# One level of fast matrix products, regrouped: narrower convolution products, a K-split output projection and a moved weight sum

## The edit

- Convolution: products 6 (E) and 3 and 5 (A) of kinds 0 and 1 are computed on 512 columns, one matmul per step of K; products 1, 7, 2 and 4 keep 514. The ScalarE copy of A is one of 512 columns.
- The sums of x for products 1, 6 and 7 are formed during the heads of the third group instead of after the heads; those for 3 and 4 come after the last spatial head instead of between heads, and TensorE waits for that of product 4 ahead of product 4.
- y lies in HBM with eight channels side by side per partition, so that a load takes 16 KB runs; the loads are split in five and one starts earlier.
- The first half of the output projection's first block goes in two rounds of eight K chunks over all eight token tiles, each round behind its own load. The sum of squares of y_a is taken behind this half instead of inside it.
- MLP down: the weight sum for product 1 is formed in the first half of its own unit instead of in the second half of the unit before (the first unit keeps its place).

```diff
@@ -109,7 +109,7 @@
-    y_d = nc.dram_tensor("y_d", [32, 128, TOK], BF16).ap()
+    y_d = nc.dram_tensor("y_d", [4, 128, 8 * TOK], BF16).ap()
@@ -224,8 +224,13 @@
+        y_dt = lambda c, k=1: y_d[c // 8][:, (c % 8) * TOK:(c % 8 + k) * TOK]
+
+
         CB = {"C": 0, "E": 2, "A": 4, "B": 6}
         wide = lambda s: pall[:, CB[s] * 512:CB[s] * 512 + 1024].rearrange("p (b c) -> p b c", c=512)[:, :, 0:257]
+
+        short = lambda q, s: q % 3 == 2 or s in "AE"
@@ -359,20 +364,21 @@
                     e.wait_ge(*act_in.at("ya", jp, f))
                     if jp > 0:
                         e.wait_ge(*ya_st[f].at(jp - 1))
-                    e.dma_start(out=y_d[16 + 2 * jp + f], in_=ys[jp % 2][f]).then_inc(*ya_st[f].on(jp))
+                    e.dma_start(out=y_dt(16 + 2 * jp + f), in_=ys[jp % 2][f]).then_inc(*ya_st[f].on(jp))
             def y_load(n, c, p, k):
-                e.dma_start(out=yT[:, p:p + k, :], in_=y_d[c:c + k].rearrange("c p t -> p c t")).then_inc(*y_in[n].on(0))
+                e.dma_start(out=view(AB, p * 2048, k * TOK, BF16), in_=y_dt(c, k)).then_inc(*y_in[n].on(0))
             for f in range(2):
                 e.wait_ge(*ya_st[f].at(6))
+            y_load(3, 25, 9, 5)
             e.wait_ge(*pe_in.at("m", 23, 1))
             y_load(0, 0, 0, 8)
-            y_load(3, 24, 8, 6)
             e.wait_ge(*pe_in.at("m", 23, 6))
             y_load(1, 8, 16, 8)
             e.wait_ge(*pe_in.at("m", 23, 7))
             y_load(2, 16, 24, 8)
+            y_load(4, 24, 8, 1)
             def xr_load(db):
                 e.dma_start(out=xr[db % 2],
@@ -747,7 +753,7 @@
-                    if q % 3 == 2:
+                    if short(q, s):
                         m = e.matmul(pst[b][:, 0:512], lhsT=l, rhs=cv_x(n, k, 2, HW), start=first and k == 0,
@@ -801,7 +807,6 @@
                     e.wait_ge(*dve_in.at("tb", 14, 1))
-                    e.wait_ge(*dve_in.at("gs", 4, 3))
                 else:
@@ -819,6 +824,8 @@
+                if q == 0:
+                    e.wait_ge(*dve_in.at("gs", 4, 3))
                 e.wait_ge(*dve_in.at("cb", q))
                 cv_mul(q, 4, "B", False, True)
@@ -839,11 +846,28 @@
+                    if db == 0 and half == 1:
+                        row = [None] * NT
+                        for z in range(2):
+                            e.wait_ge(*y_in[z].at(0))
+                            for t in range(NT):
+                                if z == 0:
+                                    row[t] = fresh(("o", 0, 1, t), dve_out, "o", 0, 1, t)
+                                m = mul(row[t], 0, 512, [(y_at(1, z * 8 + cc)[:, t * 128:(t + 1) * 128],
+                                                          ss[z][:, cc * 512:(cc + 1) * 512]) for cc in range(8)],
+                                        z == 0, z == 1)
+                                if z == 1:
+                                    m.then_inc(*pe_out.on("o", 0, 1, t))
+                        pe_out.also("tile", i)
+                        pe_out.also("tile", i + 1)
+                        i += 2
+                        continue
                     if db == 0:
-                        for n in ((0, 1) if half else (2, 3)):
+                        e.wait_ge(*dve_in.at("sqa", 7, 1))
+                        sums_by_token("ssa", dve_out, "ssa").then_inc(*pe_out.on("ssa"))
+                        for n in (2, 3, 4):
                             e.wait_ge(*y_in[n].at(0))
-                        if half == 0:
-                            e.wait_ge(*act_in.at("ya", 7, 1))
+                        e.wait_ge(*act_in.at("ya", 7, 1))
@@ -852,9 +876,6 @@
-                        if db == 0 and half == 1 and t == 2:
-                            e.wait_ge(*dve_in.at("sqa", 7, 1))
-                            sums_by_token("ssa", dve_out, "ssa").then_inc(*pe_out.on("ssa"))
@@ -1061,11 +1082,7 @@
-                if q % 3 == 2:
-                    copy(k5c[:, r], pst[CB["A"]]).then_inc(*act_in.on("k5", q))
-                else:
-                    copy(k5c[:, 2:257], pst[CB["A"]][:, 2:257])
-                    copy(k5c[:, 257:HW], pst[CB["A"] + 1][:, 0:257]).then_inc(*act_in.on("k5", q))
+                copy(k5c[:, 2:HW], pst[CB["A"]]).then_inc(*act_in.on("k5", q))
@@ -1350,13 +1367,13 @@
                             scale_u(hd - 4, p, sacc[8 + (hd - 4) * 2 + p])
                     spatial(hd - 4)
+                    if g == 2:
+                        for n in (1, 6, 7):
+                            x_quarters(n, hd - 8)
                     for p in range(2):
                         e.wait_ge(*pe_in.at("u", hd, p, "b"))
                         scale_u(hd, p, ps("u", hd, p, "b")[:])
             e.memset(k5c[:, 0:2], 0.0)
-            for n in (1, 6, 7):
-                for r in range(4):
-                    x_quarters(n, r)
             cw_landed(0)
             for n in (1, 2, 6, 5, 7):
@@ -1365,25 +1382,22 @@
             def recip(v, s, name):
                 e.reciprocal(out=v, in_=v).then_inc(*s.on(name))
 
-            for hd in (12, 13):
+            for hd in range(12, 16):
                 spatial(hd)
-            for r in range(4):
-                x_quarters(4, r)
-            for hd in (14, 15):
-                spatial(hd)
-            for r in range(4):
-                x_quarters(3, r)
+            for n in (3, 4):
+                for r in range(4):
+                    x_quarters(n, r)
             add(inv2, inv_bc, inv_bc, ALU.mult).then_inc(*dve_in.on("inv2"))
 
-            def result(q, s, lo, hi, o, src):
+            def result(q, s, n, src):
 
                 f, c = {"11": (0, 0), "12": (0, HW), "21": (1, 0), "22": (1, HW)}[s]
                 jp, kind = divmod(q, 3)
...
@@ -1413,7 +1427,7 @@
-                add(T(k22), P("E"), T(k1c)).then_inc(*dve_in.on("ca", q))
+                add(k22[:, 2:HW], pst[CB["E"]], k1c[:, 2:HW]).then_inc(*dve_in.on("ca", q))
@@ -1428,7 +1442,7 @@
-                add(T(k22), T(k22), T(kq), ALU.subtract).then_inc(*dve_in.on("cc", q))
+                add(k22[:, 2:HW], k22[:, 2:HW], kq[:, 2:HW], ALU.subtract).then_inc(*dve_in.on("cc", q))
@@ -1440,25 +1454,21 @@
-                    result(q, "12", 0, 512, None, pst[CB["A"]]).then_inc(*dve_in.on("o12", q))
-                else:
-                    result(q, "12", 0, 255, None, pst[CB["A"]][:, 2:257])
-                    result(q, "12", 255, 512, None, pst[CB["A"] + 1][:, 0:257]).then_inc(*dve_in.on("o12", q))
+                result(q, "12", 512, pst[CB["A"]]).then_inc(*dve_in.on("o12", q))
                 e.wait_ge(*dve_in.at("cc", q))
-                add(T(k22), P("A"), T(k22)).then_inc(*dve_in.on("oA", q))
+                add(k22[:, 2:HW], pst[CB["A"]], k22[:, 2:HW]).then_inc(*dve_in.on("oA", q))
                 e.wait_ge(*dve_in.at("oA", q))
-                result(q, "22", 0, 512, None, k22[:, 2:HW]).then_inc(*dve_in.on("o22", q))
+                result(q, "22", 512, k22[:, 2:HW]).then_inc(*dve_in.on("o22", q))
                 if nxt:
...
@@ -1532,7 +1542,7 @@
-                        if db == 0 and half == 1 and t == 2:
+                        if db == 0 and half == 0 and t == 0:
@@ -1762,9 +1772,11 @@
-                                steps = (1, 4, 7, 9, 11) if dl else (5, 7, 9, 11, 13)
+                                steps = (1, 4, 7, 11) if dl else (5, 7, 9, 13)
                                 if n_read in steps:
-                                    wd_sum(Q + 1, (6, 3, 1, 7, 4)[steps.index(n_read)])
+                                    wd_sum(Q + 1, (6, 3, 7, 4)[steps.index(n_read)])
+                            if half == 0 and Q > 0 and n_read == 4:
+                                wd_sum(Q, 1)
                             if half == 0 and 0 <= Q - NQ - 2 < 16:
```

More of the change, by code:

```diff
@@ L263, in build @@
         ya_st = [dma("ya_st%d" % i) for i in range(2)]
-        y_in = [dma("y_in%d" % i) for i in range(4)]
+        y_in = [dma("y_in%d" % i) for i in range(5)]
         hh_st = [dma("hh_st%d" % i) for i in range(2)]
@@ L353, in sync_engine @@
                     e.wait_ge(*act_in.at("yb", hd, h))
-                    e.dma_start(out=y_d[hd][:, h * 512:(h + 1) * 512], in_=yb[h]).then_inc(*yb_st[h].on(hd))
+                    e.dma_start(out=y_dt(hd)[:, h * 512:(h + 1) * 512], in_=yb[h]).then_inc(*yb_st[h].on(hd))
                 if hd + 2 < 16:
@@ L1321, in x_quarters @@
                                4: (XTv[:, s, 1, 0:HW], XTv[:, s, 1, 0:HW], XTv[:, s, 0, 0:HW], ALU.subtract)}[n]
-                if n in (1, 6, 7):
+                if n in (1, 7):
                     e.tensor_copy(out=o_edge(n)[:, s], in_=XTv[:, s, int(n == 7), 0:2])
@@ L1384, in result @@
                     return add(d, src, d, ALU.mult)
-                d = cS[f][:, c + lo:c + hi]
-                by = inv2[:, c + lo:c + hi] if kind == 0 else d
+                d = cS[f][:, c:c + n]
+                by = inv2[:, c:c + n] if kind == 0 else d
                 if len(src.shape) == 3:
```

(14 more changed lines are left out.)

## The program it belongs to

```python
xn = rmsnorm(h, mix_norm_g[l])
proj = jnp.einsum('bsd,de->bse', xn, w_in[l])            # D_MODEL 4096 -> 3*2048 + 2*2048
b_gate, c_gate, h_in, u, v = jnp.split(proj, split_points, axis=-1)
y_a = short_conv_mixer(b_gate, c_gate, h_in, conv_w[l])  # b * causal depthwise conv of 3 taps over (c * h)
y_b = chunked_spatial_gating(jax.nn.gelu(u), jax.nn.gelu(v), spatial_w[l], spatial_b[l])
y = jnp.concatenate([rmsnorm(y_a, conv_out_norm_g[l]), rmsnorm(y_b, gmlp_out_norm_g[l])], axis=-1)
h = h + jnp.einsum('bse,ed->bsd', y, w_out[l])
xn = rmsnorm(h, mlp_norm_g[l])
a = jnp.square(jax.nn.relu(jnp.einsum('bsd,df->bsf', xn, w_up[l])))   # D_FF 16384
h = h + jnp.einsum('bsf,fd->bsd', a, w_down[l])
return rmsnorm(h, final_norm_g)
```

## Where the time went without the edit

| what | before |
|---|---|
| median of 3 timed executions | 4921.19 us (4724.38 to 5468.45) |
| profiled execution | 4721.16 us |
| span of its slowest core | 4719.6 us (all cores 4701.9 to 4719.6) |
| mean granted TensorE clock | 0.993 to 0.995 of full speed |
| TensorE matmul busy | 4627.4 us (98%) |
| VectorE busy | 2678.8 us (57%) |
| ScalarE busy | 713.2 us (15%) |
| start of the convolution, 470 to 600 us: TensorE busy, granted clock | 111.19 of 130.00 us, 0.93 |
| three convolution units, 599.3 to 674.7 us: TensorE busy, VectorE busy | 74.49 and 45.47 of 75.40 us |
| around the start of the output projection, 1060 to 1150 us: TensorE busy, granted clock | 68.94 of 90.00 us, 0.89 |
| MLP down, 3176 to 4070 us: TensorE busy, VectorE busy | 894.00 and 665.90 of 894.00 us |

### Profiler output for the unedited kernel

The page is one execution under the profiler, slowest core; times in us unless marked ns, Lnnn a source line. Parts: engine busy times, 40 slices in busy tenths (PEclk is TensorE's granted clock), DMA queues, the critical chain, the costliest instruction groups (busy, mean ns, idle before and its releaser), DMA issues.

```text
span 4719.6 us, 61528 instructions; the slowest of 8 cores (4701.9 to 4719.6 us)
## 1 busy us (share of the span) xinstructions
PE 4627.4 (98%) x23202; PEld 2266.9 (48%) x23202; DVE 2678.8 (57%) x3527; ACT 713.2 (15%) x1220; POOL 282.8 (6%) x472
## 2 busy tenths in 40 slices
PE   8999899998999999999999999999999999999998
PEld 4444676774444444444444444444444444444443
DVE  6313565663333644444444444447777777888876
ACT  5211111010100222222222222210000000000004
POOL 1000000000000000000000000000000000000013
PEclk9999999999999999999999999999999999999999
DMA  9544345556888756666565656677767778898987
GB/s 229 101 90 85 73 88 92 95 93 167 173 174 177 146 119 135 129 130 135 122 133 124 132 125 129 128 162 155 165 161 163 174 183 194 216 207 219 213 194 276
DMA packets 277680, 708.47 MB, mean 150 GB/s; under 512 B 49424, under 2 KB 165136, under 8 KB 232848
## 3 DMA queue, kind: packets, MB, share of 16 engines
q0 software_dynamic: 62256, 399.01, 47.0%
q1 hardware_dynamic: 195328, 262.44, 18.2%
q10 hardware_dynamic: 19808, 43.09, 2.9%
HBM read 966.09 MB, written 119.54 MB: 230 GB/s over the span
## 4 chain that ended last, share of the span: by engine, by line
PE 93%; DMA 3%; DVE 2%; issue 1%; ACT 1%; SPq 0%; ACTq 0%; DVEq 0%
PE ps L642 82%; PE ps L755 7%; PE ps L751 4%; DMA TT<-h_d 1%; DVE AB L1235 1%; DMA AB<-y_d 1%; DVE TT L1235 1%; ACT TT L971 0%; ACT AB L1042 0%; DMA ws<-w_kq 0%; DMA hh_d<-TT 0%; DVE TT L1298 0%; DVE AB L1252 0%; DVE TT L1347 0%; SPq L335 0%
## 5 line engine op out<-in xcount | busy, mean ns | idle before, releaser
L1235 DVE TENSOR_TENSOR AB<-ps,AB 128x512 f32<-128x512 f32 x1385 | 924.9, 687 | 764.3 <-PE ps L642 761.9
L642 PE MATMUL ps<-AB,TT 128*128 128x512 bf16 x6096 | 1346.7, 379 | 4.8 <-DVE AB L1235 4.8
L642 PE MATMUL ps<-ws,AB 128*128 128x512 bf16 x4272 | 930.4, 380 | 28.0 <-DMA AB<-y_d 21.1
L642 PEld LDWEIGHTS ps<-AB,TT 128*128 128x128 bf16 x6096 | 596.8, 98 | 726.3 <-issue 9.2
L642 PE MATMUL ps<-AB,ws 128*128 128x512 bf16 x3872 | 859.2, 379 | 7.9 <-DVE AB L1252 3.3
L642 PEld LDWEIGHTS ps<-ws,AB 128*128 128x128 bf16 x4272 | 417.9, 98 | 535.4 <-issue 35.6
L642 PEld LDWEIGHTS ps<-AB,ws 128*128 128x128 bf16 x3872 | 376.7, 98 | 465.0 <-issue 11.9
L642 PE MATMUL ps<-AB 128*128 128x512 bf16 x1840 | 408.4, 380 | 8.1 <-DVE AB L1235 8.1
L1235 DVE TENSOR_TENSOR TT<-TT 128x512 f32<-128x512 f32 (+5 forms) x315 | 312.6, 999 | 115.6 <-ACT TT L971 100.1
L642 PEld LDWEIGHTS ps<-AB 128*128 128x128 bf16 x1840 | 179.9, 98 | 228.0 <-issue 13.5
L1235 DVE TENSOR_TENSOR TT<-ws 128x2048 bf16<-128x2048 bf16 x204 | 244.9, 1218 | 52.7 <-DMA ws<-w_cv 47.0
(11 more groups left out here) (126 smaller groups left out, 2463.6 us busy)
## 6 DMA issues: line engine op xcount, KB each, us to landing
ws<-w_up POOLq DMA_DIRECT2D x88, 1024.0 KB, 10.4
AB<-w_d POOLq DMA_DIRECT2D x80, 768.0 KB, 11.8
a_d<-AB SPq DMA_DIRECT2D x118, 448.0 KB, 4.3
ws<-w_cv POOLq DMA_DIRECT2D x48, 1024.0 KB, 10.3
TT<-w_up POOLq DMA_DIRECT2D x40, 1024.0 KB, 10.1
ws<-w_out POOLq DMA_DIRECT2D x32, 1024.0 KB, 15.0
TT<-w_d POOLq DMA_DIRECT2D x40, 768.0 KB, 18.4
ws<-w_d POOLq DMA_DIRECT2D x40, 768.0 KB, 22.7
```

What stands on the lines that cost most here:

```text
L642: m = e.matmul(bank[:, lo:lo + n], lhsT=l, rhs=r, start=first and i == 0, stop=last and i == len(pairs) - 1, skip_group_check=more)
L1235: return e.tensor_tensor(out=o, in0=a, in1=b, op=op)
```

## Forecast, written ahead of the run

The prediction took TensorE, busy 98% of the span, to set the time nearly everywhere. Its terms, 6.4 - 1 + 1 + 18 + 1 = 25 us off 4721 us, gave 4696 us, with an 80% range of 4676 to 4722 us.

## Measured

About level: a run takes 0.41% less time than it did.

| what | before | after |
|---|---|---|
| timed executions that the ratio compares | 4724.38 to 4726.65 us (3) | 4702.07 to 4711.77 us (4) |
| profiled execution | 4721.16 us | 4704.79 us |
| span of its slowest core | 4719.6 us | 4703.2 us |
| TensorE matmul busy | 4627.4 us | 4621.4 us |
| matmul instructions | 23202 | 22434 |

The ratio of after to before is 0.9959, with a 95% interval of 0.9943 to 0.9975: about 19 us, or 0.4%, faster.

A forecast was written before the change was run, and what follows sets the result against it.

The forecast's parts named there:

- the term for the output projection: Output projection's start: sooner y should win 18 us of 23.5 us of idling and slow matmuls; x still holds VectorE's drain.
- Two small gains of 1 us: Convolution's start, a shorter stretch at the low clock, and MLP down's last units, less waiting for VectorE: 1 us each.
- the convolution's gain: Convolution: 48 shorter products save 0.13 us each, 6.4 us; the seven gaps ending with VectorE swallow about 1 us.
- Start of the convolution: Before product 4: VectorE's sum at 516.88 us hardly moves; 1 us gained from a shorter stretch at the low clock.
- MLP down: 1 us forecast: MLP down: moved sum frees nothing from 3176 to 4070 us; in the last units it may cut VectorE waits, 1 us.
- The way to a slower kernel: Projection gains nothing as x lands no earlier; moved sum costs 1.5 us in each of 16 units, 24 us: about 4739 us.

## Looking back

### Why the prediction was right in its direction and wrong in its sum

The forecast was 4696 us, 25 us less than before, mostly from the output projection. Measured were 4702 to 4712 us and a ratio of 0.9959 (0.9943 to 0.9975), 19 us. The direction and the chief cause were right. The step that failed is the term for the output projection: 18 us were forecast and 14.2 us measured, because it priced nothing for the low clock behind the wait that remains. Two small gains of 1 us didn't come, and the convolution's gain, right in size, didn't add in full to the projection's.

**The main cause.** The kernel is faster because TensorE no longer waits 21.1 us for y at the start of the output projection. With the projection's part of the change alone, the ratio to the kernel before was 0.9953 (0.9935 to 0.9971), as large a gain as with all parts together. In each profile about four of the eight cores begin the convolution some 4 us after the others; these late cores set the time. Three pieces shorten their wait for y. The new order of the loads, with neither long runs nor rounds, takes it from 21.1 to 23.1 us down to 13.9 to 16.4 us; this kernel also has the sums of squares behind the first half, whose place wasn't tried by itself. Long runs in HBM and the two rounds take away the rest and replace each other: at most 4.7 us remain in one round with long runs, and at most 4.4 us in two rounds with short runs. Without both of them the slowest of four cores took 4711.6 us on average, with them 4702.1 us.

**Projection: 18 us forecast, 14.2 us measured, mis-sized.** The forecast counted 23.5 us of wait and low clock, and left 5.5 us for x, which lands late and holds VectorE's first add. This wait was foreseen well, 5.93 us on the profiled core. The close match is partly luck, as no sum gave the 5.5 us: x landed 34.7 us after the end of the convolution before, which less 27.7 us for the first half would have made 7.0 us. What the term left out is the clock behind this new wait. The sums of squares took 3.54 us instead of 1.84 us and the next 56 matmuls 13.82 us instead of 12.12 us, 3.4 us in all: 23.5 - 5.9 - 3.4 = 14.2. From the end of the convolution to the start of the MLP down the profiled cores differ by the same 14.2 us (2074.43 and 2060.24 us). A gap that gets shorter but stays still has its low clock after it; the forecast had taken the old gap's clock as won and none as lost.

**Convolution: 6.4 us forecast for 48 shorter products, 6.4 us measured at its end, about 3.6 us kept.** The price was right. 48 products fell from 3.60 to 3.47 us, and the profiled core's stretch from the second unit on fell from 582.88 to 576.49 us, a little more than the 6.4 - 1 us forecast, as the seven waits for VectorE grew by 0.3 us only. What failed was adding this in full to the projection's gain. Between the projection's part alone and the whole change the late cores differ by only 3.6 us from the convolution's start to the start of the MLP down, in one execution each. The convolution ends 6.0 us sooner on them with the whole change, but x lands only 4.4 us sooner, so they wait 5.4 to 6.2 us for x behind the first half, where they wait 2.9 to 5.8 us with the projection's part alone. So the same 20 us or so at the start of the MLP down are 6.4 + 14.2 by stretches, but 17.2 for the projection's part alone and 3.6 for the rest. Here a part of the time won before a wait that a DMA ends was spent in that wait. The Trainium skill, page "TensorE: Matmul & The Clock Gate", section "Back-to-back issue gap", gives N/2.4 + 2.5 ns for an isolated matmul of N columns at the full clock, and about 131 ns for one of 512 columns in a stream of weight loads and matmuls. For 512 columns the formula makes 215.8 ns and the trace agrees with it, with 24.24 us for 112 or 216.4 ns each, though each of these has a weight load of its own; the 131 ns don't show here. For two of 257 columns it is 219.2 ns, where the trace shows 28.77/128 = 224.8 ns, so by an estimate from the page's formula the 768 pairs would have won 2.6 us, and by the measurement it is the 6.4.

**Start of the convolution: 1 us forecast, none measured.** That regrouping VectorE's sums would leave product 4 where it was came true. It starts when the same queue of heads, x sums and adds is through, and the subtraction behind the add that it waits for starts 41.86 us after the convolution's first matmul in both kernels. The hoped-for shorter stretch at the low clock didn't come, as TensorE now waits 4.30 us just ahead of product 4, whose 32 matmuls take 5.37 us where 3.60 us is usual.

**MLP down: 1 us forecast, none measured.** TensorE has no gap in its first 850 us, so nothing could be won there, as forecast. In the last units the place of the moved weight sum changes where TensorE waits and not how long: 10.0 us on average over the cores before and after, and 11.0 us on four cores when only this sum was put back to its old place. The way from the start of the MLP down to the end is 1535.8 us before and 1535.9 us after, again as a mean over the cores.

**The way to a slower kernel** had two halves: x landing no earlier, so that the projection gains nothing, and the moved weight sum costing 1.5 us in each of 16 units. x landed sooner than before, 32.7 us after the end of the convolution instead of 34.7 us on the profiled cores, so the projection's gain stood. The meeting of the moved sum with the repairs is real, but it was seen only at the few long waits for a block from HBM. In the one pair compared TensorE went on 3.4 us after the block had come instead of 1.5 us, and the sum of all waits in this stage stayed at 10.0 us.

### What to carry to other kernels

When a wait for a load goes, look for the next thing that lands behind it, and price what is left as a wait with its low clock. Don't expect a gain that lies ahead of a wait ended by a DMA to add in full to the gain at that wait. Before splitting the work so that it may start on half of its data, look at which load lands last, at what is issued together with it, and at the length of its runs: here the new order of the loads came with some 6.5 us less of the wait, and long runs brought as much as the two rounds.

### What the runs showed of the hardware

- The length of runs shows in how soon a load lands. The same 2 MB of y, issued at the same point of the program and behind loads laid out like itself, landed 20.7 to 21.0 us after its issue in 16 KB runs and 30.9 to 33.4 us after it in 2 KB runs on the late cores, but 16.6 to 18.3 us and 17.5 to 18.4 us on the early ones.
- How long a load holds its issuing engine depends on what was issued ahead of it. A load of one channel (256 KB in 2 KB runs) held SyncE for 0.43 us behind three loads of 16 KB runs, and for 18.3 us behind three of 2 KB runs, on the slowest core of each (0.4 to 1.6 us and 7.0 to 18.3 us over all cores); each of the three in 16 KB runs held it for 0.32 us. The Trainium skill, page "DMA: Bandwidth & Descriptors", section "Issuing engines are not separate DMA queues", calls the time to start a DMA usually small relative to the DMA itself. The trace agrees for most of these loads, but not for this one: 18.3 us of the 31.1 us from its issue to its landing.
- A short wait had low clock behind it too. With the whole change TensorE waited only 1.55 us on core 0 before the sixteen one-column matmuls of the sums of squares; they took 3.02 us, and the granted clock was 0.50 in the 2 us behind them. Where no wait stood ahead of the same sixteen matmuls, as on the late cores without either piece, they took 1.84 us at a granted clock of 1.00.
- The cores fall into two groups from the first stage on. In the whole change's profile four begin the convolution at 471.97 to 472.25 us and four at 475.76 to 476.56 us. The late ones then also wait longer at the projection: for y 21.1 to 23.1 us against 18.0 to 19.4 us before, and without long runs and rounds 13.9 to 16.4 us against 0.5 us or less.
